# A hybrid encoder step: both first output blocks begun before the last head is done, a third pair of weight halves, and later query quarters

**Trace summary.** How to read it: one execution, slowest core, us unless ns; L and a number is a source line. 1 busy time by engine, 2 the same in 40 slices (tenths; PEclk the granted TensorE clock), 3 DMA queues, 4 the chain that set the end, 5 groups by cost and what they waited for, 6 DMA issues and landing times.

```text
span 2008.2 us, 38116 instructions
## 1 busy us (share of the span) xinstructions
PE 1943.9 (97%) x13886; PEld 1902.0 (95%) x13886; DVE 1342.1 (67%) x2454; ACT 792.4 (39%) x1330; POOL 1050.9 (52%) x812
## 2 busy tenths in 40 slices
PE   4999998998999999999999999999999999999998
PEld 4899997987998899999999999999999999999998
DVE  6443545343389789999999642122258999999997
ACT  5443444333344443444443443334333333333332
POOL 3221222422422677477677677700068888888860
PEclk9999999999999999999999999999999999999998
DMA  5544532121264244344444444565479999999992
GB/s 203 177 149 150 179 103 90 56 102 53 79 209 153 75 136 138 128 134 138 129 132 136 134 129 137 171 226 195 147 250 353 381 389 388 385 385 387 389 394 103
DMA packets 186962, 391.23 MB, mean 195 GB/s; under 512 B 31600, under 2 KB 100880, under 8 KB 186768
## 3 DMA queue, kind: packets, MB, share of 16 engines
q1 hardware_dynamic: 146064, 306.22, 44.3%
q0 software_dynamic: 40832, 84.26, 11.4%
HBM read 322.25 MB, written 68.09 MB: 194 GB/s over the span
## 4 chain that ended last, share of the span: by engine, by line
PE 94%; DVE 2%; ACT 2%; POOL 1%; issue 1%; DMA 0%; DVEq 0%; ACTq 0%; SPq 0%
PE bank L928 28%; PE bank L926 28%; PE bank L927 28%; PE bank L989 1%; PE bank L1311 1%; PE bank L998 1%; PE bank L1240 1%; PE bank L1212 1%; POOL h_lo L781 1%; PE bank L1043 1%; PE bank L1012 1%; DVE mixedT L1881 0%; ACT u_hi L1435 0%; DVE sq_sum L1852 0%; PE bank L1118 0%
## 5 line engine op out<-in xcount | busy, mean ns | idle before, releaser
L926 PE MATMUL bank<-h_hi,u_hi 128*128 128x272 f32 x3136 | 915.4, 292 | 23.5 <-DVE h_lo L1875 9.1
L928 PE MATMUL bank<-h_hi,u_lo 128*128 128x272 f32 x3136 | 911.0, 291 | 0.0
L927 PE MATMUL bank<-h_lo,u_hi 128*128 128x272 f32 x3136 | 906.0, 289 | 0.0
L926 PEld LDWEIGHTS bank<-h_hi,u_hi 128*128 128x128 f32 x3136 | 594.6, 190 | 30.6 <-issue 14.1
L927 PEld LDWEIGHTS bank<-h_lo,u_hi 128*128 128x128 f32 x3136 | 595.3, 190 | 0.4
L928 PEld LDWEIGHTS bank<-h_hi,u_lo 128*128 128x128 f32 x3136 | 593.7, 189 | 0.0
L833 POOL DMA_INDIRECT scratch_gates<-total,gidx x384 | 440.6, 1147 | 166.7 <-issue 115.1
L1708 ACT ACTIVATE u_hi<-wring 128x1024 fp32r<-128x1024 f32 x271 | 286.6, 1058 | 350.3 <-PE bank L928 303.3
L765 POOL TENSOR_TENSOR u_lo<-wring,u_hi 128x1024 fp32r<-128x1024 f32 x72 | 178.1, 2473 | 467.5 <-ACT u_hi L1435 379.8
L2141 DVE TENSOR_TENSOR u_lo<-wring,u_hi 128x1024 fp32r<-128x1024 f32 x252 | 309.9, 1231 | 159.3 <-ACT u_hi L1708 131.5
L926 PE MATMUL bank<-w_hi,u_hi 128*128 128x384 f32 x1016 | 339.4, 334 | 0.0
(11 more groups left out here) (296 smaller groups left out, 1685.3 us busy)
## 6 DMA issues: line engine op xcount, KB each, us to landing
wring<-in_u SPq DMA_DIRECT2D x128, 512.0 KB
wring<-in_v SPq DMA_DIRECT2D x128, 512.0 KB
scratch_act<-actb SPq DMA_DIRECT2D x128, 272.0 KB, 2.1
scratch_gates<-zeros SPq DMA_DIRECT2D x64, 384.0 KB, 4.6
g<-scratch_gates SPq DMA_DIRECT2D x32, 768.0 KB, 11.1
a<-scratch_act SPq DMA_DIRECT2D x31, 768.0 KB, 7.4
wring<-in_w_in SPq DMA_DIRECT2D x28, 512.0 KB, 3.8
wring<-in_w_x SPq DMA_DIRECT2D x24, 512.0 KB, 4.8
```

What stands on the lines that cost most here:

```text
L926: pe.matmul(out, whi, xhi, start=first, stop=False)
L927: pe.matmul(out, whi, xlo, start=False, stop=False)
L928: return pe.matmul(out, wlo, xhi, start=False, stop=last)
```

**Old kernel.**

| | before |
|---|---|
| median of 3 runs | 2009.9 us |
| profiled execution, its own time | 2010.68 us |
| its span | 2008.2 us |
| TensorE matmul busy | 1943.9 us (97%) |
| VectorE busy | 1342.1 us (67%) |
| ScalarE busy | 792.4 us (39%) |
| GpSimd busy | 1050.9 us (52%) |
| TensorE's share of the chain that ended last | 94% |

**Reference program.**

```python
mixed = concat([diff_post(od), ret_post(orr, gr)])   # 4 attention heads + 4 retention heads, 128 columns each
x = x + mixed @ w_out                                # first output projection
# cross-attention: 4 heads of 256 columns over 256 memory tokens
q = (rmsnorm(x, g_cross) @ w_xq).reshape(B, T, 4, 256)
s = einsum('bthd,bmhd->bhtm', q, mk) * 256 ** -0.5
p = softmax(s)
o = einsum('bhtm,bmhd->bthd', p, mv).reshape(B, T, 1024)
x = x + o @ w_xo                                     # second output projection
x = x + peer(rmsnorm(x, g_ffn), ...)                 # experts: 16384 single neurons, all scored densely
y = rmsnorm(x, g_final)
```

**Change tried.** It lets the pieces of blocks 0 and 1 of both projections, for the six early chunks, start before the last head ends, in four banks (MIXED_BANK, CROSS_BANK); the order of the last two chunks goes by token half instead of by block. In the last cross head the pieces stand one by one between its steps (UNITS_AT). A third pair of weight halves lies over value and key tiles that are dead by then, so that block 2 is split early, and blocks rotate over three pairs for a while (OUT_SLOT, OUT_FREE). GpSimd makes the low half of the last mixer chunk for the first token half, VectorE only that of the second. In the other cross heads the third and fourth query quarters stand after the transposes of tiles 2 and 3, no longer after the values of tiles 1 and 2, with VectorE's and ScalarE's orders fitted to it; ScalarE also copies the turned tile 3 of the last mixer stages ahead of its high halves.

```diff
@@ -291,6 +291,9 @@
         over_mem = Plan(nc, front.start_of["memT"])
         h2 = [over_mem.place("h2_hi", [P, C, T], F32R)]
         assert over_mem.end <= front.start_of["kdT"]
+        over_values = Plan(nc, front.start_of["vd"])
+        third = [over_values.place(n, [P, C, P], F32R) for n in ("third_hi", "third_lo")]
...
         MIXED_LAST = [HEADS - 1, 2 * HEADS - 1]
         CROSS_EARLY, CROSS_LAST = list(range(2 * (HEADS - 1))), [2 * HEADS - 2, 2 * HEADS - 1]
 
+        MIXED_BANK = {(0, 0): 0, (0, 1): 1, (1, 0): 2, (1, 1): 3}
+        CROSS_BANK = {(0, 0): 0, (0, 1): 1, (1, 0): 7, (1, 1): 3}
+        UNITS_AT = {0: (0, 3), ("turn", 0): (3, 3), ("values", 0): (3, 5), ("values", 1): (5, 8),
+                    2: (8, 12), 3: (12, 16), ("turn", 4): (16, 18)}
+        OUTPUT_DONE = {(0, 0): 1, (1, 0): 2, (0, 1): 3, (1, 1): 4}
...
 
+
+        OUT_SLOT = [0, 1, 2, 0, 1, 2, 0, 1, 0, 1]
+        OUT_FREE = [None, None, None, 3, 4, 6, 8, 10, 14, 16]
+        OUT_STEP = [3, 4, 5, 6, 7, None, 8, 9]
+
+        def out_halves(b):
+
+            return [third[k][:] if OUT_SLOT[b] == 2 else us[k][OUT_SLOT[b]] for k in range(2)]
 
         def results_stored(eng):
...
             of_head(HEADS - 1, GR)
+            def low_out(n, b, slot):
+                hi, lo = out_halves(b)
+                low(n + b, slot, lo, hi)
+
             for b in range(C):
-                low_block(N_WO + b, (b + 1) % 4, b % 2)
+                low_out(N_WO, b, (b + 1) % 4)
                 if b == 1:
                     low_mixed(0, MIXED_EARLY, hs)
+                elif b == 2:
+                    pool.wait_ge(first_high, 1)
+                    c = MIXED_LAST[1]
+                    pool.tensor_tensor(hs[1][:, c, half(0)], mixedT[:, c, half(0)],
+                                       hs[0][:, c, half(0)].bitcast(F32), ALU.subtract).then_inc(first_low, 1)
...
-                low_block(N_XO + b, XO_SLOT[b], b % 2)
+                low_out(N_XO, b, XO_SLOT[b])
...
@@ -1106,7 +1132,8 @@
                 if not last:
                     project(i + 1, QD, room(i, U_QD))
                 else:
-                    begin_output(0)
+                    pe.wait_ge(mixed_low, len(MIXED_EARLY))
+                    begin_output(N_WO, 0, 0, MIXED_EARLY, hs, MIXED_BANK)
...
                 else:
-                    begin_output(1)
+                    begin_output(N_WO, 0, 1, MIXED_EARLY, hs, MIXED_BANK)
                 pe.wait_ge(drms_ready, i * 2 + 2)
                 sums(ro, ro_copied, i + 2, mean_ready)
                 if not last:
                     project(i + 1, VD, room(i, U_VD))
+                else:
+                    begin_output(N_WO, 1, 0, MIXED_EARLY[:4], hs, MIXED_BANK)
                 pe.wait_ge(oc_ready, i + 1)
                 sums(sqo, dsq_ready, i * 2 + 2, dss_ready)
                 if not last:
...
+            def begin_output(n, b, h, chunks, of, to):
+
+                halves_ready(n + b)
                 for c in chunks:
-                    if c in last_ready:
-                        if of is hs and c == MIXED_LAST[1] and h == 0:
+                    product(bank[to[b, h]][:, 0:HT], b, c, h, c == 0, False, of)
+
+            def output_projection(n, taken, done, of):
+
+                for b in range(2, C):
+                    halves_ready(n + b)
+                    whi, wlo = out_halves(b)
+                    for h in range(2):
+                        pe.wait_ge(taken, b * 2 + (h + 1))
+                        for c in range(C):
+                            m = passes(bank[h][:, 0:HT], whi[:, c], wlo[:, c], of[0][:, c, half(h)],
+                                       of[1][:, c, half(h)], c == 0, c == C - 1)
+                        m.then_inc(done, 1)
+
+            def mixed_output():
+
+                begin_output(N_WO, 1, 0, MIXED_EARLY[4:], hs, MIXED_BANK)
+                begin_output(N_WO, 1, 1, MIXED_EARLY, hs, MIXED_BANK)
+                for k, c in enumerate(MIXED_LAST):
+                    for h in range(2):
+                        if k == 0:
+                            pe.wait_ge(last_low, 1)
+                        elif h == 0:
                             pe.wait_ge(first_low, 1)
                         else:
-                            pe.wait_ge(last_low, last_ready[c])
-                    m = product(bank[h][:, 0:HT], slot, c, h, c == 0, c == C - 1, of)
-                if C - 1 in chunks:
-                    m.then_inc(done, 1)
-
-            def output_projection(n, taken, done, begun, last_ready, of):
...
+                        for b in range(2):
+                            m = product(bank[MIXED_BANK[b, h]][:, 0:HT], b, c, h, False, k == 1, hs)
+                            if k == 1:
+                                m.then_inc(wo_done, 1)
+                output_projection(N_WO, wo_taken, wo_done, hs)
+
+            def crossed_output():
+
+                for h in range(2):
+                    for b in range(2):
+                        for k, c in enumerate(CROSS_LAST):
+                            if h == 0 and b == 0:
+                                pe.wait_ge(last_low, 3 + k)
+                            m = product(bank[CROSS_BANK[b, h]][:, 0:HT], b, c, h, False, k == 1, h2)
+                        m.then_inc(xo_done, 1)
+                output_projection(N_XO, xo_taken, xo_done, h2)
...
-            output_projection(N_WO, wo_taken, wo_done, MIXED_EARLY, MIXED_READY, hs)
+            mixed_output()
...
-
...
+                EARLY_UNITS = [(c, b, h) for c in CROSS_EARLY for b, h in ((0, 0), (0, 1), (1, 0))]
+                EARLY_UNITS += [(c, 1, 1) for c in CROSS_EARLY]
+
+                def begin_units(first, end):
+
+                    for c, b, h in EARLY_UNITS[first:end]:
+                        pe.wait_ge(mixed_low, len(MIXED_EARLY) + c + 1)
+                        begin_output(N_XO, b, h, [c], h2, CROSS_BANK)
+
                 def next_queries(k):
                     if not last:
                         query_unit(i + 1, k)
-                    elif k >= 2:
-                        begin_cross_output(k - 2)
+                    else:
+                        begin_units(*UNITS_AT[k])
 
                 pe.wait_ge(xq_ready, i * 2 + 2)
...
@@ -1256,13 +1304,18 @@
                     xturn(t)
                     if t + 2 < NT:
                         xscores(t + 2)
-                    if t == 0:
+                    if t == 0 and not last:
                         next_queries(1)
+                    if t == 2 or t == 3:
+                        next_queries(t)
+                    if last and (t == 0 or t == 4):
+                        begin_units(*UNITS_AT["turn", t])
                     xvalues(t)
-                    if t == 1:
-                        next_queries(2)
-                    if t == 2:
-                        next_queries(3)
+                    if last and t < 2:
+                        begin_units(*UNITS_AT["values", t])
+                if last:
+                    pe.wait_ge(xe_ready, i * NT + 5)
+                    begin_units(18, 24)
...
-            output_projection(N_XO, xo_taken, xo_done, CROSS_EARLY, CROSS_READY, h2)
+            crossed_output()
...
+            def out_high(slot, landed, b):
+
+                act.wait_ge(w_landed[slot], landed)
+                act.activation(out_halves(b)[0], wring[:, slot], ACT.Copy).then_inc(hi_ready, 1)
+
+            OUT_WO = {b: ((b + 1) % 4, 16 * (2 * HEADS + 1 + b // 4)) for b in range(2, C)}
+            OUT_XO = {b: (XO_SLOT[b], 16 * XO_TURN[b]) for b in range(2, C)}
+            for b in range(2):
+                OUT_WO[C + b] = (XQ + b, 16 * (HEADS + 1))
+            OUT_XO[C], OUT_XO[C + 1] = (0, 16 * PQ_TURN[0]), None
+
             def output_highs(k, taken, done, blocks, to):
 
 
                 for m in range(C):
-                    if blocks[m] is not None:
-                        act.wait_ge(done, 2 * (m + 1))
-                        split_high(*blocks[m], m % 2)
+                    b = OUT_STEP[m]
+                    if b is not None and blocks[b] is not None:
+                        act.wait_ge(done, OUT_FREE[b])
+                        out_high(*blocks[b], b)
                     act.wait_ge(taken, 2 * m + 4)
                     act.activation(to[0][:, m], xT[:, m], ACT.Copy, scale=gains[:, k, m:m + 1]).then_inc(xh_ready, 1)
...
                 memory_values(0)
+                turned(3)
                 if last:
                     for c in MIXED_EARLY[:3]:
                         high_mixed(c)
-                turned(3)
                 memory_values(1)
                 if last:
                     for c in MIXED_EARLY[3:]:
@@ -1584,7 +1649,9 @@
                 act.wait_ge(ro_ready, i + 1)
                 act.activation(ro[:, 0:TP], bank[2][:], ACT.Copy)
                 act.activation(ro[:, TP:T], bank[3][:, 0:TS], ACT.Copy).then_inc(ro_copied, 1)
-                if not last:
+                if last:
```

(85 more changed lines are left out.)

**Effect.** The kernel now needs 0.78% less time.

The kernel takes 1994.22 us after the change (median of five runs, 1991.97 to 1995.31) against 2008.65 us before (median of five runs, the first three of which gave the 2009.9 us above). The ratio is 0.9922, with a 95% interval from 0.9906 to 0.9938: 14.4 us less, faster beyond doubt.

A forecast was written before the change was run, and what follows sets the result against it. The prediction took TensorE to bound the kernel (94% of the chain that ended last). Gains of 7.5, 7.2 and 1.5 us sum to 16.2 us, less about 1 us for new waits, 15 us: 1994.5 us, range 1989 to 2003.

The forecast's parts named there:

- First projection: First projection: twelve early pieces, 4.5 us, fit into waits; block 2 starts near 349.2 us, 7.5 us earlier.
- The step that failed: First projection: second token half comes about 0.9 us earlier, as VectorE no longer stops for the first.
- The clock: First projection, 345 to 350 us: the granted clock of 0.50 behind the long waits should vanish with them.
- Second projection: Second projection: 12 new early pieces fill holes and the 1.85 us wait; block 2 near 504.3, not 511.56: 7.2 us.
- The looped cross heads: Other cross heads: moved quarters cover two waits of about 0.5 us; ScalarE's later split takes some back: 1.5 us together.
- New waits: Whole kernel: about 1 us taken off the summed gain of 16.2 us for new waits.
- The slow side: Attention steps: pieces wait for GpSimd's low halves, ScalarE's later split holds turned tiles; about 2013 us; slower by over 0.3%: 0.04.

**Why the prediction was right.**

The forecast was 1994.5 us, within 1989 to 2003 us; the measured median is 1994.22 us. The main cause of the outcome is the one that it named: TensorE, which carries 94% of the chain that ends last, waits less, because work it had to do anyway stands in its waits. Of the 15.8 us between the two traces, 9.8 us are TensorE's idle time (64.3 to 54.5 us). With the twelve early pieces of the first projection's block 1 alone put back behind the last low halves, the kernel took 2003.55 us, against 1994.22 us; there 20 pieces stood behind that wait, where the kernel before had 17, so this is more than the change gained there. With the third and fourth query quarters of the looped cross heads (the three before the last) put back, and VectorE's and ScalarE's orders with them, it took 1998.58 us. The second projection's pieces were not put back alone, so their share is read from the traces.

The total was hit closely by luck: misses in the terms cancelled. The terms add up to 15 to 15.2 us, which from 2009.9 us gives 1994.7 to 1994.9 us and not 1994.5; and five runs put the kernel before at 2008.65 us, so that the forecast stood for 15.4 us less and 14.4 us less were measured.

- **First projection, 7.5 us forecast at block 2.** It was 6.4 us (350.30 against 356.67 us), and 5.73 us by the first cross scores, where a wait of 0.39 us before block 3 is paid too. The step that failed is that the last low half would come earlier, since VectorE no longer stops for the first token half (0.9 us). That saving came: from the start of the product with the last retention gate to the restart of TensorE with the last low half it is 6.64 instead of 7.58 us. But that product itself started 1.39 us later, so the last low half came at 348.69 instead of 348.24 us. GpSimd's new early split of block 2's weights had stretched an earlier VectorE product, that of the last attention chunk, from 0.79 to 2.42 us. With that pass held back until later, this one took 0.79 us and block 2 started 0.97 us earlier.
- **The clock.** That the half-speed stretch behind the long waits would vanish held: from 345 to 350 us the granted clock rose from 0.50 to 1.00 (from 1.2 to 2.4 GHz). Idle matmuls set into the waits of the kernel before, with no work moved, kept the clock up there as well and made the stretch behind the waits 1.88 us shorter in the first and 1.34 us shorter in the second projection. So about 3.2 of the projections' 12.5 us (5.73 and 6.77) is clock. It is hardly more than 5.2 us, by which TensorE's busy time fell in these two stretches; the rest comes from moving work and from having block 2 ready.
- **Second projection, 7.2 us.** It was 6.77 us, from the last head's scores to block 2. The wait of 1.85 us vanished, and 8 pieces stood behind it instead of 20.
- **The looped cross heads, 1.5 us together.** This term was undersized: 3.88 us, from a period of 24.32 to one of 23.03 us. The forecast counted two covered waits of about 0.5 us and let ScalarE's later weight split take half of it back. The waits for the turned tiles 2 and 3 (0.51 and 0.54 us) did vanish, and the one before the values of tile 4 grew only from 0.41 to 0.51 us. That leaves 0.95 us of waits a head. The other 0.35 us is TensorE's busy time (68.61 to 67.56 us in three heads): two groups of eight value matmuls, which had stood behind those waits, took 1.05 instead of 1.16 us each; where the last 0.1 us lies is not shown.
- **New waits, about 1 us in all.** They are the residual's additions before blocks 2 and 3, 0.60, 0.39, 0.22 and 0.40 us, 1.6 us together; the last of them falls behind the stretches counted above.
- **The third pair.** The forecast took for granted that block 2 can start as soon as block 0 is summed. With two pairs of weight halves instead of three the kernel took 2000.96 us, and block 2 waited 3.25 and 2.87 us for its low half. The early pieces are worth their full time only with this buffer.

The slow side (pieces that wait for GpSimd's low halves) showed as one wait of 0.66 us in the last cross head and as 0.34 us more before the first early pieces of the last mixer head (0.93 to 1.27 us).

**What to carry to other kernels.**

Where an in-order engine sets the time, look for work that is ready ahead of each of its waits and move it there; the gain is the moved time, plus, here, what the half-speed clock behind the long waits had cost. Then follow the next dependence: what had been hidden behind the moved work (here the split of the next weights) now needs a buffer of its own. When a helper engine gets an earlier pass, check in the new trace which operations of its neighbour became longer beside it, and set the pass where the neighbour runs operations that it does not disturb.

**What the runs showed of the hardware that was not expected.**

**GpSimd and VectorE.** In the kernel after, a GpSimd subtraction of 1024 elements a partition (336.48 to 338.86 us) held a VectorE product of two tensors that began at 337.02 us until 339.44 us, 2.42 us instead of 0.79. A reciprocal, with one input tensor, overlapped the same pass by half a microsecond and took its usual 3.55 us; with the pass held back to 341.94 us, the product took 0.79 us and a reciprocal of half the size ran wholly beside the pass in its usual 1.85 us. The same lengthening showed after block 1, where GpSimd made two splits in a row; GpSimd's row and VectorE's timeline of the kernel after:

```profile
350.50 5.25 POOL L782 TENSOR_TENSOR u_lo<-wring,u_hi 128x1024 fp32r<-128x1024 f32 x2 [3.73 <-ACT u_hi L1511]
```

```profile
351.10 2.39 DVE L2099 SCALAR_TENSOR_TENSOR h_lo<-xT,gains,h_hi 128x544 fp32r<-128x544 f32 x1 [0.60 <-ACT h_hi L1528]
353.41 2.92 DVE L1922 TENSOR_TENSOR sq_sum<-sq_sum,sq 128x544 f32<-128x544 f32 x1
356.36 0.79 DVE L2110 TENSOR_TENSOR xT<-bank,xT 128x272 f32<-128x272 f32 x2
357.07 0.78 DVE L2099 SCALAR_TENSOR_TENSOR h_lo<-xT,gains,h_hi 128x544 fp32r<-128x544 f32 x1
357.76 0.72 DVE L1922 TENSOR_TENSOR sq_sum<-sq_sum,sq 128x544 f32<-128x544 f32 x1
```

This is what delays the additions before block 3, which start at 356.36 us, right behind these operations; block 2's wait has another cause, since the additions that it waits for were done by 350.50 us, when GpSimd's passes began. The Trainium skill, page "SBUF — State Buffer", section "Who interferes with whom", says that VectorE and GpSimd share a pair of ports as an exclusive lock, and that a VectorE instruction with two SBUF inputs contends with a GpSimd instruction that reads SBUF. These rows agree: the product that began 0.54 us into GpSimd's pass ended only at 339.44 us, 0.58 us after the pass (338.86 us), and that is less than the 0.79 us that it takes by itself.

**The clock in the middle of a head.** In two profiles, both with the old order of the query quarters, one looped head ran its scores at half speed without a long wait ahead. With the quarters put back in the kernel after, eight score matmuls took 3.61 us instead of 1.97 us, and the head 25.98 us; with idle matmuls in the kernel before, it was 3.57 us and a head of 25.92 us. In both, the two waits just ahead were 0.54 and 0.41 us. The windows of the first of these profiles there:

```profile
450.00:452.00 2.00, 1.59 (x15) 1.39 (x14) 0.42 (x1) 0.56 (x2) 1.59 (x1) 1.00 0.22 15
452.00:454.00 2.00, 2.00 (x7) 1.67 (x7) 0.23 (x1) 0.00 (x0) 0.75 (x1) 0.52 0.52 172
```

The profile of the kernel before shows no such head, and those with the new order show none either. Whether the fuller heads of the new order prevent it stays open: two heads are too few to tell.

The same two profiles also ran the first early pieces of block 0 in the last mixer head at half speed: from 330 to 332 us the granted clock was 0.50 and 0.52, and 1.00 in the other five. The wait right ahead does not tell them apart: it was 1.25 us with the quarters put back and 1.27 us in the kernel after, where the clock stayed up. What does stays open. In these two profiles such places cost about 3.3 and 2.6 us together (1.7 and 1.0 us before the projection, 1.6 us in the head), and no run shows their cause.
